# A decoder layer on eight cores: VectorE's weight sums behind product P1, the splits of T4 behind P6

**Profile.** One profiled execution on the slowest core, in us unless ns is written; L12 is line 12 of the kernel. 1 busy time (PEld: TensorE's weight loads), 2 busy tenths in 40 slices (PEclk: granted clock), 3 DMA queues, 4 the chain that ended last, 5 costly groups with the idle time before them and its releaser, 6 DMA issues.

```text
span 767.8 us, 11283 instructions; the slowest of 8 cores (758.1 to 767.8 us)
## 1 busy us (share of the span) xinstructions
PE 740.3 (96%) x4398; PEld 703.6 (92%) x4398; DVE 552.2 (72%) x760; ACT 388.8 (51%) x548; POOL 59.6 (8%) x75
## 2 busy tenths in 40 slices
PE   8979999999899999999999999998999899899996
PEld 7979999999899999999999999888999787678885
DVE  5986687866868778677537634669644689999886
ACT  6865544444444445353334433554322567697773
POOL 0010000000000000000001202477001000000000
PEclk9989999999999999999999999999999999999999
DMA  8912144444221313194112215582315689999960
GB/s 243 330 26 106 58 134 159 138 143 156 80 85 56 111 55 110 55 287 158 55 55 64 101 55 164 199 298 77 130 70 219 190 316 297 339 311 317 329 228 27
DMA packets 44124, 121.62 MB, mean 158 GB/s; under 512 B 2531, under 2 KB 27395, under 8 KB 34183
## 3 DMA queue, kind: packets, MB, share of 16 engines
q1 hardware_dynamic: 41944, 113.64, 44.2%
q0 software_dynamic: 1984, 7.25, 3.4%
q10 hardware_dynamic: 144, 0.01, 0.0%
HBM read 120.32 MB, written 7.13 MB: 166 GB/s over the span
## 4 chain that ended last, share of the span: by engine, by line
PE 83%; DVE 9%; ACT 3%; issue 3%; DMA 1%; SPq 0%; ACTq 0%; DVEq 0%
PE bank L1751 27%; PE bank L1753 26%; PE bank L1752 26%; DVE wl L1217 5%; PE bank L1984 1%; ACT wh L841 1%; DMA x<-xT 1%; PE bank L1971 1%; DVE rstd L1227 1%; PE bank L1906 0%; PE bank L1774 0%; ACT op_h L896 0%; DVE uTl L1659 0%; DVE square L1648 0%; ACT sp L1117 0%
## 5 line engine op out<-in xcount | busy, mean ns | idle before, releaser
L1217 DVE TENSOR_TENSOR wl<-raw,wh 128x2048 fp32r<-128x2048 f32 x56 | 134.9, 2416 | 35.7 <-ACT wh L841 35.5
L841 ACT ACTIVATE wh<-raw 128x2048 fp32r<-128x2048 f32 x56 | 106.8, 1910 | 42.7 <-PE bank L1753 31.2
L1751 PE MATMUL bank<-xh,wh 128*128 128x352 f32 (+2 forms) x360 | 118.9, 330 | 3.0 <-DVE qBl L1498 3.0
L1752 PE MATMUL bank<-xl,wh 128*128 128x352 f32 (+2 forms) x360 | 117.7, 327 | 0.0
L1753 PE MATMUL bank<-xh,wl 128*128 128x352 f32 (+2 forms) x360 | 117.5, 326 | 0.0
L1751 PE MATMUL bank<-T_h,op_h 128*128 128x352 f32 x320 | 104.7, 327 | 6.3 <-ACT u L991 5.6
L1753 PE MATMUL bank<-T_h,op_l 128*128 128x352 f32 x320 | 104.0, 325 | 0.0
L1752 PE MATMUL bank<-T_l,op_h 128*128 128x352 f32 x320 | 103.7, 324 | 0.0
L1751 PE MATMUL bank<-B_h,op_h 128*128 128x352 f32 x304 | 99.6, 328 | 2.0 <-DVE B_l L1235 1.8
L1753 PE MATMUL bank<-B_h,op_l 128*128 128x352 f32 x304 | 98.4, 324 | 0.0
L1752 PE MATMUL bank<-B_l,op_h 128*128 128x352 f32 x304 | 98.3, 323 | 0.0
(11 more groups left out here) (280 smaller groups left out, 1483.1 us busy)
## 6 DMA issues: line engine op xcount, KB each, us to landing
raw<-stream SPq DMA_DIRECT2D x78, 1024.0 KB, 8.1
beside<-stream SPq DMA_DIRECT2D x16, 512.0 KB, 9.0
bias_rep<-bias_rows SPq DMA_DIRECT2D x5, 1280.0 KB
beside<-stream SPq DMA_DIRECT2D x6, 1024.0 KB, 12.1
x<-xT SPq DMA_DIRECT2D x2, 1408.0 KB, 12.4
xr<-x_rows SPq DMA_DIRECT2D x5, 512.0 KB, 14.6
x<-xT SPq DMA_DIRECT2D x7, 352.0 KB, 9.4
bias_l<-bias_rep POOLq DMA_DIRECT2D x2, 768.0 KB, 13.8
```

Source lines behind the costliest of these rows:

```text
L841: nc.scalar.activation(like_raw(wh[w_slot(u)], u), raw_of(u), ACT.Copy).then_inc(w_high, 1)
L1217: nc.vector.tensor_tensor(to, whole, hi, ALU.subtract).then_inc(w_low, 1)
L1751: nc.tensor.matmul(out, w[0], x_[0], start=first, stop=False, skip_group_check=True)
L1752: nc.tensor.matmul(out, w[0], x_[1], start=False, stop=False, skip_group_check=True)
```

**Old kernel.**

| | before |
|---|---|
| time, median of 3 (lowest to highest) | 770.0 us (767.35 to 851.11) |
| profiled execution | 769.62 us, span of its slowest core 767.8 us |
| spans of the 8 cores | 758.1 to 767.8 us |
| PE busy | 740.3 us, 96% |
| DVE busy | 552.2 us, 72% |
| ACT busy | 388.8 us, 51% |
| chain that ended last | PE 83%, DVE 9%, ACT 3%, issue 3%, DMA 1% |

**Computes.**

```python
def swiglu(x, w_gate, w_up, w_down):
    return (jax.nn.silu(x @ w_gate) * (x @ w_up)) @ w_down
...
    h = x + 0.5 * swiglu(rms_norm(x, ffn1_norm), ffn1_w_gate, ffn1_w_up, ffn1_w_down)
```

**Modification.** For steps from 2 on, DVE makes S1, S3 and S2 of the next step in its turn behind P1 instead of in its turn behind P2, where they followed the gate scaled_gate(f, 0). Once, at step 2, ACT's high parts of T4 move from its turn behind P1 to its turn behind P6 (there ahead of the copy u2), and DVE's low parts of T4 likewise. The arithmetic is the same.

```diff
@@ ScalarE
                 f, p = PRODUCTS[step - 1] if step else (0, None)
-                if (f, p) == (PLAIN, "P1"):
+                if (f, p) == (PLAIN, "P6"):
                     sum_high("T4")
@@ VectorE
                     plain_gate(0, 0)
                     plain_gate(0, 1)
+                if p == "P1":
+                    weight_sums(f + 1, ("S1", "S3", "S2"))
                 if p == "P7":
                     dve.wait_ge(*passed((f, "P7")))
                     dve.wait_ge(p5_done, f - PLAIN + 1)
                     nc.vector.tensor_tensor(c22[:], bank_of("Y", f)[:, 0:HALF], c22[:], ALU.add).then_inc(c22_done, 1)
                 if p == "P2":
                     scaled_gate(f, 0)
-                    weight_sums(f + 1, ("S1", "S3", "S2"))
                 if p == "P5":
                     weight_sums(f + 1, ("S4",))
```

**Effect.** Run time went down by 0.5%.

The changed kernel takes 764.12 us (median of 8, 762.47 to 766.61) beside 770.58 us of the kernel before in the same set: ratio 0.995, 95% interval 0.9925 to 0.9974, so 2.0 to 5.8 us less.

A forecast was written before the change was run, and what follows sets the result against it. TensorE was taken as the bound of the first feed-forward stage, stopping only for late inputs. About 2 to 2.5 us at the start plus 1 to 1.5 us behind a late load gave 3.5 us off 770.0: 766.5 us, range 762.5 to 770.5.

The forecast's parts named there:

- Steady steps: Steady period of the first feed-forward stage: copies are in time, so moving DVE's sums removes nothing there.
- The copy u: First blocks: with S2 done before ScalarE wants it, u ends near 50.9 us and P7 starts about 3.3 us earlier.
- c22: First blocks: DVE's queue up to c22 holds the same work, so c22 moves only about 1.5 us; P3 waits 2.3 us.
- Half of the clock loss back: After the 3.5 us stop some 2.7 us are lost to clock; half may return, net 2 to 2.5 us at the start.
- The 0.6 us at P6: First blocks: T4's high parts leave the copy t of P1, so P6 starts 0.6 us earlier.
- The second wait: After a late weight load: a 2.1 us wait, with S2 again behind a gate; expected gain 1 to 1.5 us.
- The sum of 3.5 us: Whole kernel: the gain at the start plus that at the wait after a late load, 0.5% of 770.0 us.
- The time of 766.5 us: Whole kernel: predicted time, range 762.5 to 770.5 us; chance 0.96 of staying within 2%.
- The way to the other side: DVE delivers c22 and gates late, P3 and P4 stop longer than P7 did, clock halved: about 773 us; no separate chance.

**Why the sum was right, and how its parts fared.**

The main cause: in a Strassen step of products P1 to P7, TensorE starts P7 only when ScalarE has copied P6 out of its bank (the copy u). That copy stood in ScalarE's queue behind the split of the weight sum S2, and S2 stood in VectorE's (DVE's) queue behind a gate. With the sums in front of the gate the wait for u at the first Strassen step fell from 3.5 to 0.9 us on every core, while 2.1 us came back as a new wait at P3; and on cores whose weight load came late, the chain from the copy of P1 to the copy of P6 fell from 6.72 to 5.18 us. The time went from 768.19 us (770.58 with all eight executions) to 764.12 us (ratio 0.995, 0.9925 to 0.9974). The first part shortens every core: the fastest takes 755.3 us on average, beside 757.8 and 757.3 us for the kernel before in two other sets. The second acts only on cores with a late load, which are often among the slowest, and the slowest core is the metric.

- **Steady steps, where the copies are in time, give nothing: right.** With the sums moved from step 3 on alone the fastest core took 757.9 us, beside 757.8 before.
- **The copy u, said to end near 50.9 us, P7 3.3 us earlier: right.** It ended at 50.51 us, and P7 began at 50.56 instead of 54.20 us.
- **c22, DVE's sum of P5 and P7, held by DVE's queue, so that P3 stops for 2.3 us: right.** It was 2.1 us. With the low parts of the token sum T4 taken from in front of c22 it fell to 0.5 us and the kernel took 762.7 us, so the queue is the reason.
- **Half of the clock loss back, net 2 to 2.5 us at the start: right in size.** Stops of 4.1 us became 3.0. The mean clock over 40 to 70 us, 0.89 on four cores and 0.94 on four before, became 0.94 on five and 1.00 on three: what was missing to 1 went from 0.085 to 0.04 on average. With late loads removed from both kernels (the bias-row transfers ahead of them spread out), in one set, the fastest core is 2.3 us shorter. The 0.6 us at P6, which T4's move takes away, are part of that sum but no gain of their own: with T4's splits put back the stops were 2.9 us instead of 3.0.
- **The second wait, behind a late weight load, 1 to 1.5 us: right in mechanism, not settled in time.** The chain got 1.54 us shorter, as sized. But the prediction took it as one wait of 2.1 us on the one core that its rows showed. With the sums behind the gate it appears on three or four cores of a profiled execution, on some twice in a row (3.6 us in two stops on core 0 of the kernel before), and lowers the clock behind it: on five of seven such cores with the sums behind the gate, on one of twelve with them in front. With only the later sums moved the slowest core lost 2.8 us and the ratio was 0.995 (0.991 to 0.999), that is 0.8 to 6.9 us, which holds 1 to 1.5 us as well as more.
- **The sum of 3.5 us, adding both pieces: right in total; adding them is not shown.** With the sums moved at the first Strassen step alone, and T4's splits with them, the fastest core was 1.5 us shorter, yet the time did not move measurably (ratio 1.000, 0.9968 to 1.0032). Late loads are one reason, for they still stopped the slowest core of the profiled execution for 3.5 us; a wait of 2.9 us for a query operand in a later stage, on the same core, is another, and the moved sums lie far ahead of it. That interval still allows 2.5 us, so how the 3.9 us (0.5%) divide between the two parts on the slowest core is open.
- **The time of 766.5 us: 2.4 us above the measured 764.12, from its base.** It was counted from 770.0 us, the median of three executions of which one took 851.11 us. Counted from 768.19 us, 3.5 us less is 764.7 us.
- **The way to the other side, gates and c22 so late that P3 and P4 stop longer than P7 did: did not happen.** c22 made P3 stop for 2.1 us, less than 3.5, and P4 shows no wait.

That late loads come from the bias-row transfers in the same queue is shown on the waits: with those transfers spread over fourteen steps no later stop was left on any of sixteen cores. What spreading them gives in time was not resolved (ratio 1.000, 0.9949 to 1.0051).

**What to carry to other kernels.**

Before moving work within an in-order engine's queue, follow that queue to the next operand that TensorE will want: a wait that is taken away at one product can come back at the next one that stands behind the same work, here 2.1 us at P3 out of 3.5 at P7. Put work with the latest deadline last; T4's low parts were wanted only by P4, and behind c22 they left no new wait at P4. When the metric is the slowest of several cores, read the waits of all cores, since a change that shortens every core need not show if another event picks the slowest one.

**What the runs showed of the hardware.**

The same stop did not cost the same clock on each core. With a stop of 2.1 us the clock fell to half on five cores of the changed kernel and stayed at full on three, in one execution and at the same place in the program; over the three profiled executions with that stop (the changed kernel, the start alone changed, and the changed kernel with the bias rows spread) it fell on sixteen of 24 cores. With 3.5 us it fell on all eight cores of the kernel before, for longer on four of them (mean 0.89 over 40 to 70 us, 0.94 on the others). With stops of 0.9 and 0.5 us only it stayed at 1.00 there on all eight. On core 6 of the changed kernel the twelve matmuls of P3 took 3.5 us (56.75 to 60.26) where twelve take 1.9 at full clock, so of two stops of one length one can cost 1.6 us more, and that by itself makes cores differ.

The clock also fell where TensorE did not stop. Between about 80 and 88 us sixteen small matmuls (33*128, 33x320) stand between two Strassen products; no wait of TensorE shows between 74 and 95 us on any core. On core 6 of the changed kernel the products behind them ran at half clock, on core 5 at full, as the second matmul behind them shows:

```profile
84.39 0.49 PE L1754 MATMUL bank<-T_l,op_h 128*128 128x352 f32 x1
```

```profile
83.13 0.33 PE L1754 MATMUL bank<-T_l,op_h 128*128 128x352 f32 x1
```

The first twelve matmuls behind them took 3.53 us on core 6 and 2.02 us on core 5. Over all eight profiled executions 28 of 64 cores show such a fall, three of the kernel before and three of the changed one.
